# A sixteen-unit recurrence: state products as one group, cross terms behind the second step, queries transposed first

### What does this kernel compute?

```python
def wkv_scan(r, decay, k, v, a_vec, b_vec, s0, reverse):
    def step(s, inp):
        r_t, w_t, k_t, v_t, a_t, b_t = inp
        sa = jnp.einsum('bhvk,bhk->bhv', s, a_t)
        s = s * w_t[:, :, None, :] + sa[..., None] * b_t[:, :, None, :] + v_t[..., None] * k_t[:, :, None, :]
        return s, jnp.einsum('bhvk,bhk->bhv', s, r_t)
    xs = tuple(jnp.swapaxes(t, 0, 1) for t in (r, decay, k, v, a_vec, b_vec))
    s_final, ys = lax.scan(step, s0, xs, reverse=reverse)
    return jnp.swapaxes(ys, 0, 1), s_final
...
for d in range(N_DIRS):
    reverse = d == 1
    dec_c, k_c, a_c = dirs_c[d]
    yc_d, s_ctx = wkv_scan(r_c, dec_c, k_c, vh_c, -kk_c, kk_c * a_c, s0, reverse)
    dec_x, k_x, a_x = dirs_x[d]
    yx_d, _ = wkv_scan(r_x, dec_x, k_x, vh_x, -kk_x, kk_x * a_x, s_ctx, reverse)
```

### Which lines change?

It reorders pieces within the round on three engines and moves some waits with them; the arithmetic is the same. On TensorE the four y_state products of a unit stand together in the next round behind sums, ht comes behind step 2, mt directly ahead of kv and behind dx 2, logits ahead of dx 2, y_inside behind step 5, and the transposes of rt (turn_queries) ahead of those of At, Bt and Kt. On VectorE the bonus sum goes behind turn_x 2, the offsets ahead of place 2, keys ahead of place 3, with the product bb split off as directions behind turn_x 4, save_ht behind place 3, exclude ahead of turn_x 4, and decay_r ahead of begin_x. On ScalarE the rt copy comes first of the copies, decays ahead of state 0 with the chunk decays split off behind it, and the exclusive decay behind state 4.

```diff
--- before.py
+++ after.py
@@ -2858,19 +2858,28 @@
 
             def turn(u, b):
                 if b == 0:
-                    pe.wait_ge(rt_ready.sem, u + 1)
                     if u < units - 1:
                         pe.wait_ge(pc_ready.sem, u + 2)
                     else:
                         pe.wait_ge(lr_masked.sem, u)
                         pe.wait_ge(lakv_saved.sem, u)
-                elif b == 2 and u < units - 1:
-                    pe.wait_ge(sums_excl.sem, u + 2)
+                elif b == 2:
+                    pe.wait_ge(r_saved.sem, u + 1)
                 src, made, done = ((At, at_ready, turned_a), (Bt, bt_ready, turned_b), (Kt, kt_ready, turned_k))[b]
                 pe.wait_ge(made.sem, u + 1)
                 for t in range(4):
                     last = pe.transpose(self.psum[:, F[b], cols(t)], src[u % 3][:, cols(t)], ident[:, :])
                 last.then_inc(*done.up())
+
+            def turn_queries(u):
+                pe.wait_ge(rt_ready.sem, u + 1)
+                if u < units - 1:
+                    pe.wait_ge(sums_excl.sem, u + 2)
+                else:
+                    pe.wait_ge(lakv_saved.sem, u)
+                for t in range(2):
+                    last = pe.transpose(self.psum[:, F[2], cols(t)], rt[:, cols(t)], ident[:, :])
+                last.then_inc(*turned_r.up())
 
             def scores_ab(u):
                 d = u % 2
@@ -2882,14 +2891,11 @@
                             last = pe.matmul(self.psum[half(c), F[h ^ c], n * 256 + t * HD:n * 256 + (t + 1) * HD],
                                              lhs[half(h), at_], rhs[half(h), at_], start=True, stop=True)
                 last.then_inc(*scored_ab.up())
-                pe.wait_ge(k_saved.sem, u + 1)
-                for t in range(2):
-                    last = pe.transpose(self.psum[:, F[2], cols(t)], rt[:, cols(t)], ident[:, :])
-                last.then_inc(*turned_r.up())
 
             def scores_kr(u):
                 d = u % 2
                 pe.wait_ge(x_begun.sem, u + 1)
+                pe.wait_ge(k_saved.sem, u + 1)
                 pe.wait_ge(r_saved.sem, u + 1)
                 for base, lhs, rhs, tl in ((0, KT, ART[d], range(2)), (0, KT, AT, range(2, 4)), (384, BT, RT[d], range(2))):
                     for t in tl:
@@ -2907,7 +2913,7 @@
             def lak_values(u):
                 i = u // 2
                 pe.wait_ge(lak_masked.sem, u + 1)
-                pe.wait_ge(r_saved.sem, u + 1)
+                pe.wait_ge(k_saved.sem, u + 1)
                 for t in range(4):
                     for h, c in quads:
                         last = pe.matmul(self.psum[half(c), F[2], t * P + h * HD:t * P + (h + 1) * HD],
@@ -3032,6 +3038,7 @@
             sums(1)
             values(pe, 3, 0)
             values(pe, 3, 1)
+            turn_queries(0)
             for n in range(3):
                 turn(0, n)
             values(pe, 3, 2)
@@ -3044,43 +3051,40 @@
                     values_saved(pe, 4)
                 if l is not None:
                     z(l, 1)
-                if e is not None:
-                    y_state(e, 6)
                 if b is not None:
                     gw(b)
                 if l is not None:
                     dx(l, 1)
                     lak_values(l)
                     z(l, 2)
-                if b is not None:
-                    mt(b)
-                if e is not None:
-                    y_state(e, 7)
-                if l is not None:
-                    dx(l, 2)
                 if g is not None:
                     logits(g)
                 if s == units + 2:
                     output_gates()
+                if l is not None:
+                    dx(l, 2)
                 if b is not None:
+                    mt(b)
                     kv(b)
-                    ht(b, 0)
                 if l is not None:
                     z(l, 3)
-                if b is not None:
-                    ht(b, 1)
                 if g is not None:
                     sums(g)
+                if e is not None:
+                    for n in range(4, 8):
+                        y_state(e, n)
                 if l is not None:
                     dx(l, 3)
                 if b is not None:
                     step(b, 1)
-                    y_inside(b)
                 if l is not None:
                     z(l, 4)
                 if b is not None:
                     step(b, 2)
+                    ht(b, 0)
+                    ht(b, 1)
                 if f is not None:
+                    turn_queries(f)
                     turn(f, 0)
                     turn(f, 1)
                 if l is not None:
@@ -3093,14 +3097,13 @@
                     z(l, 5)
                 if b is not None:
                     step(b, 4)
-                    y_state(b, 4)
                 if f is not None:
                     scores_ab(f)
                 if l is not None:
                     dx(l, 5)
                 if b is not None:
                     step(b, 5)
-                    y_state(b, 5)
+                    y_inside(b)
                 if f is not None:
                     scores_kr(f)
                 if b is not None:
@@ -3119,6 +3122,8 @@
                 dve.wait_ge(w_logits.sem, u + 1)
                 dve.tensor_tensor(tiles(th_w), bank4(F[0]), row(i, d, 4), ALU.add).then_inc(*w_added.up())
                 dve.wait_ge(a_logits.sem, u + 1)
+                if u:
+                    dve.wait_ge(b_ready.sem, u)
                 dve.tensor_tensor(tiles(th_a), bank4(F[1]), row(i, 2 + d, 4), ALU.add).then_inc(*a_added.up())
 
             def masks(u):
@@ -3168,6 +3173,8 @@
                     dve.wait_ge(bt_ready.sem, u)
                 dve.scalar_tensor_tensor(out=kd, in0=th_a, scalar=-1.0, in1=t1, op0=ALU.add, op1=ALU.mult)\
                     .then_inc(*kd_ready.up())
+
+            def directions(u):
                 dve.wait_ge(nk_ready.sem, u // 2 + 1)
                 dve.scalar_tensor_tensor(out=bb, in0=th_a, scalar=1.0, in1=nk, op0=ALU.add, op1=ALU.mult)\
                     .then_inc(*b_ready.up())
@@ -3266,22 +3273,28 @@
                 g, f, l, b, e = (u if 0 <= u < units else None for u in (s, s - 1, s - 2, s - 3, s - 4))
                 if l is not None:
                     masks(l)
-                if l is not None:
                     place(l, 1)
                     turn_x(l, 2)
-                if e is not None:
-                    save_y(e)
+                if f is not None:
+                    sum_bonus(f)
+                if g is not None:
+                    add_offsets(g)
                 if l is not None:
                     place(l, 2)
                     turn_x(l, 3)
-                if g is not None:
-                    add_offsets(g)
                 if s == units + 2:
                     variance(0)
                     variance(1)
                     scale(0)
                 if b is not None:
                     save_mt(b)
+                if g is not None:
+                    keys(g)
+                if e is not None:
+                    save_y(e)
+                if l is not None:
+                    place(l, 3)
+                if b is not None:
                     save_ht(b)
                 if s == units + 2:
                     add_rows(0)
@@ -3291,15 +3304,16 @@
                     gate(1)
                     modulate()
                 if g is not None:
-                    keys(g)
+                    exclude(g)
                 if l is not None:
-                    place(l, 3)
                     turn_x(l, 4)
                 if g is not None:
-                    exclude(g)
+                    directions(g)
                 if l is not None:
                     place(l, 4)
                     turn_x(l, 5)
+                if g is not None:
+                    decay_r(g)
                 if f is not None:
                     begin_x(f)
                 if l is not None:
@@ -3311,9 +3325,6 @@
                     turn_x(f, 1)
                 if g is not None:
                     decay_a(g)
-                if g is not None:
-                    decay_r(g)
-                    sum_bonus(g)
 
         @self.block.scalar
         def _(act):
@@ -3343,6 +3354,8 @@
                     act.wait_ge(bt_ready.sem, u)
                 act.activation(Pinv, self.psum[:, F[2], :], ACT.Exp, bias=bias[1], scale=-0.5 * CS).then_inc(*pinv_ready.up())
                 act.activation(Pin, self.psum[:, F[2], 0:SEQ], ACT.Exp, bias=bias[0], scale=0.5 * CS).then_inc(*pin_ready.up())
+
+            def chunk_decays(u):
                 act.wait_ge(sums_all.sem, u + 1)
                 act.activation(PC[:, u % 4, :], self.psum[:, F[1], 0:8], ACT.Exp, bias=self.decay_bias[:, 6:7], scale=0.5 * CS)\
                     .then_inc(*pc_ready.up())
@@ -3387,17 +3400,19 @@
             save_values(act, 1)
             tanhs(0)
             decays(0)
+            chunk_decays(0)
```

(13 more changed lines are left out.)

### What does the profiler show before the change?

How to read it: one execution, slowest core, us unless ns; L and a number is a source line. 1 busy time by engine, 2 the same in 40 slices (tenths; PEclk the granted TensorE clock), 3 DMA queues, 4 the chain that set the end, 5 groups by cost and what they waited for, 6 DMA issues and landing times.

```text
span 2917.6 us, 56415 instructions
## 1 busy us (share of the span) xinstructions
PE 2663.8 (91%) x24182; PEld 1779.7 (61%) x24182; DVE 1366.9 (47%) x1878; ACT 983.7 (34%) x1705; POOL 189.3 (6%) x195
## 2 busy tenths in 40 slices
PE   8999999999999999999999998899999989766666
PEld 6877877878878878875433333344778865332222
DVE  5776566877866567643100001423777773000001
ACT  4435655444446555531200100202555542000000
POOL 0102000000002000000000000002333310000000
PEclk9999999999999999999999999999999999987787
DMA  8764335776763347642899999822100017999997
GB/s 304 274 258 161 127 131 210 302 267 244 297 236 135 125 166 286 229 176 107 346 421 421 421 421 421 328 81 101 42 11 17 11 47 282 421 421 421 421 419 323
DMA packets 103997, 716.99 MB, mean 246 GB/s; under 512 B 11949, under 2 KB 14381, under 8 KB 19801
## 3 DMA queue, kind: packets, MB, share of 16 engines
q1 hardware_dynamic: 93016, 663.75, 57.8%
q10 hardware_dynamic: 10752, 49.81, 4.5%
HBM read 711.65 MB, written 1.86 MB: 245 GB/s over the span
## 4 chain that ended last, share of the span: by engine, by line
PE 61%; DMA 20%; DVE 10%; ACT 6%; issue 2%; SPq 0%; ACTq 0%; DVEq 0%
DMA weight_ring<-in_stream 20%; PE banks L2130 9%; PE banks L667 7%; PE banks L669 6%; PE banks L668 6%; PE banks L1960 3%; PE banks L2495 3%; PE banks L1103 3%; PE banks L1105 2%; PE banks L1104 2%; PE banks L2539 2%; ACT front L1371 2%; PE banks L1263 1%; PE banks L2935 1%; PE banks L2021 1%
## 5 line engine op out<-in xcount | busy, mean ns | idle before, releaser
L2130 PE MATMUL banks<-weight_ring,scratch 128*32 128x256 f32 (+1 forms) x4256 | 560.3, 507 | 148.6 <-DMA weight_ring<-in_stream 147.0
L2130 PEld LDWEIGHTS banks<-weight_ring,scratch 128*32 128x32 f32 (+1 forms) x4256 | 183.1, 129 | 505.9 <-DMA weight_ring<-in_stream 258.7
L664 DVE TENSOR_TENSOR split_high<-weight_ring,split_high 128x1024 fp32r<-128x1024 f32 x198 | 242.5, 1238 | 124.0 <-ACT split_high L659 121.8
L659 ACT CAST split_high<-weight_ring 128x1024 fp32r<-128x1024 f32 x198 | 206.8, 1052 | 272.8 <-PE banks L669 199.3
L2281 DVE TENSOR_TENSOR scratch<-scratch,banks 128x512 f32<-128x512 f32 (+1 forms) x32 | 17.8, 555 | 561.5 <-PE banks L2130 561.5
L1463 DVE TENSOR_TENSOR split_high<-weight_ring,split_high 128x1024 fp32r<-128x1024 f32 x128 | 160.2, 1262 | 160.9 <-ACT split_high L1356 160.8
L667 PE MATMUL banks<-split_high,features_low 128*128 128x512 f32 x480 | 189.9, 396 | 0.2 <-DVE resid L700 0.2
L669 PE MATMUL banks<-split_high,features_high 128*128 128x512 f32 x480 | 187.1, 390 | 0.0
L668 PE MATMUL banks<-split_high,features_high 128*128 128x512 f32 x480 | 186.8, 389 | 0.0
L1356 ACT CAST split_high<-weight_ring 128x1024 fp32r<-128x1024 f32 x128 | 133.0, 1049 | 150.1 <-PE banks L1105 144.2
L2190 ACT ACTIVATE scratch<-banks 128x512 f32<-128x512 f32 (+1 forms) x32 | 15.7, 491 | 477.7 <-PE banks L2130 477.7
(11 more groups left out here) (448 smaller groups left out, 4870.2 us busy)
## 6 DMA issues: line engine op xcount, KB each, us to landing
weight_ring<-in_stream SPq DMA_DIRECT2D x628, 1024.0 KB, 9.8
scratch<-in_kept ACTq DMA_DIRECT2D x24, 1024.0 KB, 7.6
scratch<-in_pair_rows ACTq DMA_DIRECT2D x8, 448.0 KB, 3.7
scratch<-in_kept ACTq DMA_DIRECT2D x6, 512.0 KB, 5.5
scratch<-in_lora ACTq DMA_DIRECT2D x2, 1536.0 KB, 9.3
front<-in_gain_rows ACTq DMA_DIRECT2D x5, 512.0 KB, 3.7
bias<-bias_rows SPq DMA_DIRECT2D x1, 2304.0 KB
scratch<-in_routing ACTq DMA_DIRECT2D x1, 1040.5 KB, 4.9
```

Source lines behind the costliest of these rows:

```text
L659: act.copy(split[i % 4][0], source(i)).then_inc(*self.rounded.up())
L664: dve.tensor_tensor(lo, source(i), hi.bitcast(F32), ALU.subtract).then_inc(*self.rest.up())
L2130: last = pe.matmul(self.psum[q * M:(q + 1) * M, (GATE, UP, DOWN)[part], 0:W], left, w[j][:, q * W:(q + 1) * W], start=(k == 0), stop=(k == ...
```

### What were the times without the change?

| what | value |
|---|---|
| time, median of three runs | 2922.47 us |
| span of the profiled execution | 2917.6 us |
| TensorE matmul busy | 2663.8 us (91%) |
| VectorE busy | 1366.9 us (47%) |
| ScalarE busy | 983.7 us (34%) |
| stretch 2060 to 2380 us (the recurrence): TensorE, VectorE, ScalarE, GpSimd busy | 298.82, 241.83, 180.65, 101.33 us of 320.00 |
| granted TensorE clock, share of DMA in that stretch | 0.99, 0.05 |
| DMA share from 2410 us to the end | 0.94 |

### What was predicted before the run?

It took each round to be bound by two chains in turn, VectorE early and ScalarE late. Of 1.2 us saved early it kept about 0.5 us over some 14 rounds: 2922.5 - 7 = 2915.5 us, range 2904 to 2926.

### Faster or slower?

New time over old: 1.0123, so slower.

The change makes the kernel slower. The changed kernel takes 2958.46 us (median of five, 2944.04 to 2959.7) against 2922.38 us (2920.13 to 2925.99): 36.1 us more, a ratio of 1.0123 with a 95% interval of 1.0105 to 1.0141. The profiled execution of the changed kernel was its quickest, 2944.04 us with a span of 2942.2 us, so its trace shows 24.6 of the 36.1 us. No kept trace shows the rest: the other four executions took 2958.12 to 2959.7 us, and one of them had the same mean granted clock as the profiled one (0.961 over the whole span).

The account below looks back on a forecast made before the run.

Parts of the forecast that it names:

- Masks and lak products: Early in the round, VectorE's rt product and bonus sum go later, so masks and lak products start about 0.66 us sooner.
- The reason given: Early in the round, the lak products on TensorE wait 0.57 us behind VectorE's rt product and bonus sum.
- The four state products as one group: On TensorE, grouped state products take 0.25 us each against about 0.36 us scattered, saving 0.45 us a round.
- The two query transposes beside the others: On TensorE, the query transposes, a group of their own before, save some 0.1 us beside the other transposes.
- All early savings together: Early in the round, the savings of 0.66, 0.45 and 0.1 us come to 1.2 us.
- waited off late in the round: The late ScalarE chain keeps its length, so most of the 1.2 us is lost waiting; about 0.5 us a round stays.
- The rival that the forecast gave a chance of 0.17: On VectorE, save_ht stalls on late Ht products, delaying dx 4, z 5 and B about 0.5 us: 2929.5 us; slower 0.17.
- A gain in the recurrence: DMA feeds the following expert stage and hardly ran during the recurrence, so the 7 us gain reaches the end.
- chains of waits: TensorE looks almost full, but two chains bind the round in turn: VectorE's work early, ScalarE's chain late.

### Why was the prediction wrong?

The forecast was 2915.5 us, 7 us faster, with a range up to 2926; the kernel took 2958.5 us, 36 us longer than before. The main cause is one order on VectorE. The change puts the Ht products behind step 2 on TensorE, and on VectorE the save of Ht ahead of the exclusive sum and of the fourth transposes of X. VectorE has its inputs for both of these once place 3 is done, but waits 1.65 us in nearly every round (2.62 us in one of 13) for Ht, which nothing needs so soon. With these two operations ahead of the save and nothing else touched, the changed kernel took 2928.0 us, 8 us over the kernel before in the runs beside it (2920.0 us): 28 of the 36 us were back. With the Ht products and their save moved alone (and the inside products of y, which have to follow them), the kernel before went from 2920.0 to 2962.5 us, so this part is enough for the whole loss.

- Masks and lak products were to start 0.66 us sooner. In rounds at full clock the masks start 1.0 us sooner on average (2.30 us into the round, against 3.29) and the lak products 0.4 us (3.67 against 4.10). The reason given was misread in part. In the round that the forecast used, the first eight lak products had already started at 2200.85, behind the mask (2200.05 and 0.68 us long), and the gap of 0.57 us came in the middle of them with no releaser, so it was not a wait for VectorE. In six other rounds the lak products did wait for the mask, 4.3 us in all; in the changed kernel they never do.
- The four state products as one group were to save 0.45 us. The group issues even quicker than estimated, 0.58 us for four where 1.0 us was assumed, but no gain in time can be told: scattered again, the changed kernel took 2961.5 us with a ratio to the kernel before of 1.0138 (1.0122 to 1.0155), where that of the changed kernel is 1.0123 (1.0105 to 1.0141). The gaps without a releaser between the small products are 21.7 us with the group and 11.7 us without it (over 330 us of recurrence), some 0.7 us a round, near to what the group gains (0.86 us, four times 0.36 less 0.58). Why they grow, no run shows. The two query transposes beside the others were to save 0.1 us, and did: 0.25 us from their start to the next group's, against 0.37.
- All early savings together were put at 1.2 us a round. From the scores to the third dx products a round at full clock got 0.6 us shorter (12.63 us against 13.22).
- Of these savings most was to be waited off late in the round, with 0.5 us kept. This is the step that failed. The forecast named the wait for the Ht products but let it do no more than eat the early gain. In fact the stretch from the third to the fourth dx products, in which this wait falls, grew from 3.27 to 5.30 us in every round at full clock. That is 2.0 us of loss against 0.6 us of gain, and a round lengthened from 21.83 to 23.38 us.
- The rival that the forecast gave a chance of 0.17 was that the save of Ht stalls the sum and the fourth transposes, for 0.5 us a round and 2929.5 us. This was the mechanism that ruled, and its size was off by a factor of four: 2.0 us a round and not 0.5. The order could have been walked through from the rows of before: step 1, z 4 and step 2 follow dx 3 on TensorE, the Ht products take about 1 us more, and only then do the save, the sum and 1.3 us of transposes begin.
- A rival that the forecast did not name is that the query transposes do the harm because they wait for the exclusive sum. It is true by itself and not the cause here. Alone on the kernel before, that move cost 17 us (2937.4 against 2920.0 us). Undone in the changed kernel, it gave back nothing that can be told (2955.8 us, ratio 1.0130, 1.0113 to 1.0147), since dx 4 and the copy of B waited for the late transposes and for bb behind them.
- A gain in the recurrence was to pass through to the end. The loss did, within some 6 us: the 15 rounds grew by 30.4 us and the whole span by 24.6 us in the profile of the changed kernel, by 28.6 and 33.9 us with the Ht products moved alone.
- The clock was not in the forecast at all. In the profile before, the 13 rounds ran at a granted clock of 1.00. In the changed kernel six of the 13 have stretches at 0.50 (1.2 of 2.4 GHz), and cost 12.5 us more than as many of the others. In the round of 27.17 us the clock fell at about 2190.5 us, after TensorE had stood still for 1.40 us without a releaser:

```profile
2188.92 0.55 PE L2933 MATMUL banks<-scratch 64*64 64x32 f32 x24 [1.40 <-issue]
```

The Trainium skill, "TensorE: Matmul & The Clock Gate", section "HAM oscillation — how this bites in real kernels", tells of a kernel whose array falls to the lower clock time and again because it keeps waiting for DMAs. The trace agrees in part: this fall, too, came behind a wait. But the sum of the waits does not decide it. From 2062 to 2376 us TensorE waited 18 us in the kernel before and 49 us in the changed one, and with the query transposes moved alone 36.5 us, where the clock stayed at 1.00 in all 13 rounds; with the Ht move alone the profile showed only small falls (0.93 in two rounds, 0.98 in one), yet the kernel was as slow. What brings a fall about stays open.

With the sum and the fourth transposes ahead of the save, the changed kernel is still 8 us over the one before. Its rounds at full clock take 22.09 us, 0.26 us over 21.83, or 3 us in 13 rounds. In its profiled execution, at 2937.7 us the longest of ten, three rounds fell to a clock of 0.70 to 0.75 and cost 18 us. Whether the low clock also makes up what is left in the other nine, no kept trace shows.

TensorE's busy share said little here, and the forecast rightly named chains of waits instead. The share was 93% (298.82 of 320.00 us) in the recurrence. The Trainium skill, "Perfetto Trace Analysis", section "Identifying the Most-Contended Engine", says that matmul busy share is not a good measure of how near to its limit TensorE is. The trace agrees: the same 712 products of a round were busy for 20.54 us in the kernel before (of 21.89 us) and for 19.35 us in the changed one (of 24.14 us), both at full clock.

### What carries over to other kernels?

In a pipeline of engines with fixed orders, a wait costs not its own consumer but everything behind it in that engine's order. When a producer is moved later, look at what stands behind the operation that takes its result, and put ahead of it whatever already has its inputs; here this alone was worth 28 us of 36. Cost such a move by walking one round from a common start, operation by operation, on each engine that has a wait, and take the latest of the chains, rather than by adding up savings and subtracting a guess. Compare a mean over the rounds at one clock, not one round with one round: the part from the scores to dx 3 varied from 11.56 to 13.45 us in one trace. A move that costs 17 us alone can cost nothing inside a larger wait, so undo it in the changed kernel too before it is blamed.

### What did the runs show of the hardware?

- A row of four state products (eight 128*64 matmuls in the trace) takes 0.58 us from its start to the next group's, against about 0.36 us for each product that stands alone among those of 64x64 tiles (2203.67 to 2204.03 us in the kernel before).
- The granted clock of TensorE showed 0.50 in whole stretches: the eight transposes of A and B took 1.91 us there and 1.04 us at 1.00. The rows at 0.50, from the round of 27.17 us, with the queries' transposes ahead of the eight:

```profile
2198.00 0.66 PE L2881 MATMUL banks<-ident,scratch 128*128 128x128 f32 x2 [1.22 <-DVE scratch L3184]
2198.45 1.91 PE L2871 MATMUL banks<-ident,scratch 128*128 128x128 f32 x8
```

- The kernel before scatters less than some variants with such rounds: ten runs with the sum ahead spread over 19 us (2918.49 to 2937.7), thirteen of the kernel before over 9 us (2914.57 to 2923.59). That the clock does it is not shown; with the queries put back, where two rounds of the profile ran at 0.76, four runs spread over 4 us.
- Long rows of small products show gaps of up to 2 us with no releaser. With the state products scattered among them these gaps were fewer over the same stretch, 11.7 us in place of 21.7 in the changed kernel and 13.5 in place of 22.4 with the sum ahead.
